# Deferring the mLSTM head-norm tail and the output projection into the next segment's projections

## The chip, the cores and the metric

The kernel runs on the eight cores of one Trainium2 chip. Each core computes one of the eight sequences of the batch on its own, with all the weights, and nothing is exchanged. The metric is the device time of the slowest core, in microseconds (us). TensorE (PE) does the matrix products, ScalarE (ACT) activations and scaled copies, VectorE (DVE) elementwise work and reductions, GpSimd (POOL) and SyncE (SP) start the DMAs.

## The reference

Four layers, each a token mixer and a squared-ReLU MLP, both with a residual scaled by ALPHA and a layer norm behind them. D_MODEL is 1024, the sequence 2048.

```python
def hybrid_mixer(x, w_in, b_gate, w_conv, hn_g, w_pool, pool_scale, w_out):
    u = x @ w_in
    qk = silu(causal_conv(u[..., OFF_Q:OFF_V], w_conv))
    ...
    h = mlstm_chunkwise(q, k, v, i_pre, f_pre).reshape(B, S, 4, 128)
    mu = h.mean(-1, keepdims=True)
    var = square(h - mu).mean(-1, keepdims=True)
    h = ((h - mu) * rsqrt(var + LN_EPS)).reshape(B, S, 512) * hn_g
    y_m = sigmoid(u[..., OFF_O:OFF_P]) * h
    y_p = multiscale_pool(u[..., OFF_P:D_IN], w_pool, pool_scale)
    return concatenate([y_m, y_p], axis=-1) @ w_out

for l in range(4):
    x = layer_norm(ALPHA * x + hybrid_mixer(x, ...), ln1_g[l], ln1_b[l])
    x = layer_norm(ALPHA * x + square(relu(x @ w1)) @ w2, ln2_g[l], ln2_b[l])
```

In the mLSTM, h is num / max(|den|, exp(-m)). The mean and variance of a head can therefore be taken of num, and the division folded into the scale of the norm, which is what both kernels do.

## The kernel before, in words

The activations of a sequence stay on chip, channels on partitions: XF (f32, residual) and XB (bf16, matmul input), each 8 x [128 x 2048]. A layer walks the sequence in four segments of 512 frames (NSEG, s = 0 to 3), then does the MLP in four quarters q of four blocks tb each (ffn1, ffn2). All instructions are written out in one order; a tracker (class Trk) puts a semaphore wait before an instruction wherever it needs the result or the buffer of another. Each engine works strictly in the order written. One rule of the tracker matters here: a PSUM bank that an instruction reads is entered as written (line 103), so two readers of one bank, on whatever engines, also wait for each other.

A segment is a list of phases (lines 817 to 827):

- phase_gates (379): 8 matmuls for the 8 gate rows, an ACT copy to G8, three small SP DMAs through memory. The gate arithmetic is put off as four pieces t0 to t3, run in phase_pool.
- phase_qk (449), for q and then for k: for each head h, main(h) is 8 matmuls, a DVE copy of the halo into UQ (471), an ACT copy of the product into UQ (472), a DVE copy of the new halo (474, waits for the ACT copy), and four DVE operations that build the diagonal matrices DG (478); conv(h) is 4 matmuls with DG on UQ and an ACT Silu. UQ and DG have two buffers each. main(h+1) is written ahead of conv(h).
- phase_o (511): output gate, 32 matmuls and 4 Sigmoids into YM; then phase_ktok, 16 transposes of KT.
- phase_pool (523), phase_v (572): 32 matmuls each, the pooling matmuls, VP and YP.
- phase_mlstm (587): four chunks c of 128 frames. A chunk is: scores on PE into a bank of rot, DVE mask into AT (612), matmuls for the state update, DVE scaling of C (619), ACT copy of C to CB (622), then the output matmuls into bank bO[c] and the denominators into bank 4, then DVE adds to C (635, 637). After the four chunks comes the **tail** (645 to 682): three DVE operations on the denominators; for each chunk a DVE sum (650), an ACT Square into SQ (651), a DVE sum of SQ (652); five small DVE operations; Ln and Exp on ACT (660, 661); two DVE operations (662, 663); 16 ACT copies with scale and bias from PSUM into HN (668); 16 transposes of HN on PE (675); 8 DVE multiplications into YM (680).
- phase_outproj (684): 8 x 8 matmuls of w_out with YM and YP; DVE adds each result to XF (694).

The layer norms are a queue, `side` (789): enqueue_ln adds seven items, ln_a parts 0, 1, 2 (each of parts 0 and 1 is 8 ACT operations into RB and RSQ and 8 matmuls, part 2 is three DVE and two ACT operations) and four ln_b (each 4 DVE and 4 ACT operations over two of the 8 channel blocks). pop_side takes one item at given places: four in phase_pool, four in phase_v, four in phase_outproj, four in each ffn1 block, three in each ffn2 block. Part 0 of ln_a reserves two PSUM banks until part 2, and phase_mlstm first takes items until none is reserved (588). A step that needs a norm drains the queue up to it (841): phase_gates of segment s needs the second norm of the layer before, ffn1 of block tb in each quarter needs the first norm of block tb.

Weights come through a ring of four slots RG, 1 MB each (written out of f32 in DRAM), filled by POOL in the order of `plan` (281). release() starts the fill of the entry four places on, as soon as PE has read the slot. The order of plan for a segment is q, k, o, p, v, wo0, wo1. PSUM banks are taken in rotation by nb(), except in phase_mlstm, which uses banks 0 to 3 for the outputs, 4 for denominators and 5 to 7 in rotation.

Of the kernel before, what the change touches and what calls it, by code (L numbers as in the profile page):

```python
# [17 lines left out]
NSEG = 4  # L18
# [108 lines left out]
def build(depth=4, last_unscaled=True, dbg=None):  # L127
# [18 lines left out]
    with es:  # L146
# [131 lines left out]
        def dve(fn, R, W):  # L278
            T.op("dve", fn, R=R, W=W)

        plan = []
        for l in range(L):
            for s in range(NSEG):
                for kind, c0 in (("q", 0), ("k", 512), ("o", 1544), ("p", 2056), ("v", 1024)):
                    plan.append((kind, w_in_d[l][:, c0:c0 + 512].rearrange("(k p) n -> p k n", p=128), "kn"))
                for i in range(2):
                    plan.append((f"wo{i}", w_out_d[l][:, i * 512:(i + 1) * 512].rearrange("(k p) n -> p k n", p=128), "kn"))
            for q in range(4):
                for i in range(2):
                    c0 = q * 1024 + i * 512  # L290
                    plan.append((f"w1{i}", w_ff1_d[l][:, c0:c0 + 512].rearrange("(k p) n -> p k n", p=128), "kn"))
                for i in range(2):
                    r0 = q * 1024 + i * 512
                    plan.append((f"w2{i}", w_ff2_d[l][r0:r0 + 512, :].rearrange("(j p) n -> p j n", p=128), "jn"))
# [80 lines left out]
                    R=psk(b), W=[("XB", d, tb) for d in range(dg * 4, dg * 4 + 4)])  # L375

        gate_tails = {}

        def phase_gates(l, s):
            cols = slice(s * SEG, (s + 1) * SEG)  # L380
# [12 lines left out]
            T.dma("sp", d_g[0], gscr_d[l, s], G8[0:8, :], R=[("G8",)], W=[("gscr",)])  # L393
            T.dma("sp", d_g[1], GI[0:16, :], gscr_d[l, s, 0:4, :].rearrange("g (c t) -> (g c) t", t=128), R=[("gscr",)], W=[("GI",)])
            T.dma("sp", d_g[2], GF[0:16, :], gscr_d[l, s, 4:8, :].rearrange("g (c t) -> (g c) t", t=128), R=[("gscr",)], W=[("GF",)])
            def t0():
# [4 lines left out]
                dve(lambda e: e.tensor_tensor(out=GI[:, :], in0=GI[:, :], in1=NA[:, :], op=ALU.add), R=[("GI",), ("NA",)], W=[("GI",)])
                dve(lambda e: e.tensor_reduce(out=GM[:, 2:3], in_=GI[:, :], axis=AX.X, op=ALU.max), R=[("GI",)], W=[("GM", 2)])
                dve(lambda e: e.tensor_scalar(out=GM[:, 0:1], in0=NA[:, 127:128], scalar1=-1.0, scalar2=None, op0=ALU.mult),
                    R=[("NA",)], W=[("GM", 0)])
                dve(lambda e: e.tensor_tensor(out=GM[:, 1:2], in0=GM[:, 2:3], in1=GM[:, 0:1], op=ALU.add),
                    R=[("GM", 2), ("GM", 0)], W=[("GM", 1)])
# [42 lines left out]
        def phase_qk(l, s, which):  # L449
# [137 lines left out]
        def phase_mlstm(l, s):  # L587
            while reserved:
                pop_side(1)
            scb3 = SCB[:, :].rearrange("p (h c) -> p h c", c=4)  # L590
            bO = [0, 1, 2, 3]
            bX = 4
            rot = [5, 6, 7]
            pX = PS[bX]
            kX = [("PS", bX)]
            ri = 0
            pOs = []
            for c in range(4):
# [35 lines left out]
                else:  # L634
# [4 lines left out]
            def smv(i):  # L639
                return SM[:, i, :]  # L640

            def smc(i, c):
                return SM[:, i, :].rearrange("p (h c) -> p h c", c=4)[:, :, c]
            DNA, DN, RDN, SUM_, SSQ, MEAN_, EX2, VAR, R2, TT, SS, NBB = range(12)
            dve(lambda e: e.tensor_tensor(out=smv(DNA), in0=pX[:, 0:16], in1=THRT[:, 0:16], op=ALU.max), R=kX + [("THRT",)], W=[("SM", DNA)])
            dve(lambda e: e.scalar_tensor_tensor(out=smv(DN), in0=pX[:, 0:16], scalar=-1.0, in1=smv(DNA), op0=ALU.mult, op1=ALU.max),
                R=kX + [("SM", DNA)], W=[("SM", DN)])
# [7 lines left out]
            dve(lambda e: e.tensor_tensor(out=smv(EX2), in0=smv(MEAN_), in1=smv(MEAN_), op=ALU.mult), R=[("SM", MEAN_)], W=[("SM", EX2)])
            dve(lambda e: e.scalar_tensor_tensor(out=smv(VAR), in0=smv(SSQ), scalar=1.0 / 128, in1=smv(EX2), op0=ALU.mult, op1=ALU.subtract),
                R=[("SM", SSQ), ("SM", EX2)], W=[("SM", VAR)])
            dve(lambda e: e.tensor_tensor(out=smv(R2), in0=smv(RDN), in1=smv(RDN), op=ALU.mult), R=[("SM", RDN)], W=[("SM", R2)])
            dve(lambda e: e.tensor_tensor(out=smv(TT), in0=smv(R2), in1=smv(VAR), op=ALU.mult), R=[("SM", R2), ("SM", VAR)], W=[("SM", TT)])
            act(smv(TT), smv(TT), AF.Ln, R=[("SM", TT)], W=[("SM", TT)], bias=LN_EPS)  # L660
            act(smv(TT), smv(TT), AF.Exp, R=[("SM", TT)], W=[("SM", TT)], scale=-0.5)
            dve(lambda e: e.tensor_tensor(out=smv(SS), in0=smv(TT), in1=smv(RDN), op=ALU.mult), R=[("SM", TT), ("SM", RDN)], W=[("SM", SS)])
            dve(lambda e: e.scalar_tensor_tensor(out=smv(NBB), in0=smv(MEAN_), scalar=-1.0, in1=smv(SS), op0=ALU.mult, op1=ALU.mult),  # L663
                R=[("SM", MEAN_), ("SM", SS)], W=[("SM", NBB)])
            for c in range(4):
                for h in range(4):
                    col = h * 4 + c
                    act(HN[:, c, h, :], pOs[c][:, h, :], AF.Identity, R=psk(bO[c]) + [("SM", SS), ("SM", NBB)], W=[("HN", c)],
                        scale=SM[:, SS, col:col + 1], bias=SM[:, NBB, col:col + 1])
            for pr in range(2):  # L670
                bT = rot[pr]
# [145 lines left out]
        for l in range(L):  # L817
            for s in range(NSEG):
# [62 lines left out]
```

How the kernel before makes its waits and increments, by code:

```python
    def _wait(self, e, deps, en):  # L70
        for sid, (sh, v) in deps.items():
            if sid == en:
                if en == "pe" or v > e["cnt"] or os.environ.get("NO_OWN_WAIT"):
                    continue
            if e["seen"].get(sid, 0) >= v:
                continue
            e["eng"].wait_ge(sh, v)
            e["seen"][sid] = v
            self.n_wait += 1
# [21 lines left out]
    def op(self, en, fn, R=(), W=(), inc=True):  # L101
# [4 lines left out]
        ins = fn(e["eng"])  # L106
        if inc:
            ins.then_inc(e["sem"], 1)
            e["cnt"] += 1
# [17 lines left out]
def build(depth=4, last_unscaled=True, dbg=None):  # L127
# [722 lines left out]
                for di in range(4):  # L850
                    d = dg * 4 + di
                    tp(PS[b][:, di * 128:(di + 1) * 128], XF[:, d, tt * 128:(tt + 1) * 128], IDENTF[:, :],
                       R=[("XF", d, tb), ("IDENTF",)], W=psk(b, di * 128, di * 128 + 128), inc=(di == 3))
                if dg == 0:
                    act(xs[:, 0:512], PS[b][:, :], AF.Identity, R=psk(b), W=[("XS", tt % 2)])
                else:
                    dve(lambda e, xs=xs, b=b: e.tensor_copy(out=xs[:, 512:1024], in_=PS[b][:, :]), R=psk(b), W=[("XS", tt % 2)])
            T.dma("sp", d_y[tt % 2], y_d[tt * 128:(tt + 1) * 128, :], xs, R=[("XS", tt % 2)], W=[("Y", tt)])
        for dd in d_y:
            nc.sync.wait_ge(dd["sem"], dd["cnt"])
        build.stats = dict(n_wait=T.n_wait, cnt={k: v["cnt"] for k, v in T.E.items()})
    return nc
```

## Time and profile before

| | |
|---|---|
| three runs | 4264.11, 4265.16 and 4359.22 us, median 4265.16 us |
| the profiled execution, its own time | 4265.47 us |
| its span, slowest core | 4264.3 us (cores 4253.8 to 4264.3) |
| PE busy (matmuls) | 3375.2 us, 79% |
| DVE busy | 1616.0 us, 38% |
| ACT busy | 1591.9 us, 37% |
| mean granted TensorE clock | 0.882 of full speed |

The span is that of one execution, from the first to the last instruction of its slowest core; 1.2 us of the execution's own time lies around it. In rows of a timeline the first number is the start in us from the beginning of the span, the second the duration; in square brackets stands how long the engine had been idle, and what ended that. Equal instructions that follow each other are merged (x16), the duration then being that of the whole row.

### The profile page before, as it was taken

The numbers are of one execution on the slowest core, as the hardware profiler recorded it, in microseconds if no ns is written. First come the engines' busy times: TensorE is split into PE (matmuls) and PEld (weight loads), VectorE is DVE, ScalarE is ACT, GpSimd is POOL, SyncE is SP. The second block draws the span as 40 slices with busy tenths as digits, with TensorE's granted clock in tenths as the row PEclk, the third lists the DMA queues.
The fourth block names the chain that finished last, engine by engine and source line by source line (L and its number), as shares of the span: only waits on it lengthen the run. The fifth ranks groups of instructions, "written<-read, shape, count | busy, mean of one in ns | idle before, by whom it ended". The sixth has DMA issues, their size and how long they took to land.

```text
span 4264.3 us, 50810 instructions; the slowest of 8 cores (4253.8 to 4264.3 us)
## 1 busy us (share of the span) xinstructions
PE 3375.2 (79%) x16067; PEld 1533.7 (36%) x16067; DVE 1616.0 (38%) x3832; ACT 1591.9 (37%) x2652; POOL 156.5 (4%) x205
## 2 busy tenths in 40 slices
PE   5767779998676669999767666999976577699993
PEld 3323334443332233444323232444432233344442
DVE  2344343333435443323353444333244443433344
ACT  2344441113455453111345544211245554421146
POOL 0000000000000000000000000000000000000000
PEclk9878879999887779999978877999997788799996
DMA  6535412222442332222224432122242243122201
GB/s 133 65 45 70 68 22 40 40 40 31 63 60 40 50 60 40 40 40 36 38 45 65 60 55 45 20 40 40 40 63 44 36 70 60 30 40 40 40 1 79
DMA packets 179516, 206.39 MB, mean 48 GB/s; under 512 B 8344, under 2 KB 158648, under 8 KB 179256
## 3 DMA queue, kind: packets, MB, share of 16 engines
q0 software_dynamic: 170816, 184.63, 29.5%
q1 hardware_dynamic: 8440, 18.50, 1.3%
q8 instruction: 138, 2.26, 0.2%
q14 instruction: 122, 1.00, 0.1%
HBM read 379.08 MB, written 8.65 MB: 91 GB/s over the span
## 4 chain that ended last, share of the span: by engine, by line
PE 65%; ACT 14%; DVE 9%; issue 8%; DMA 3%; ACTq 0%; DVEq 0%; POOL 0%; SPq 0%; POOLq 0%
PE PS L265 64%; ACT XB L276 3%; ACT HN L276 3%; ACT XF L276 1%; ACT RB L276 1%; DVE XF L737 1%; DVE XF L736 1%; PE PS L268 1%; DMA GW<-w_in 1%; DVE SM L650 1%; ACT ARENA L276 1%; ACT SQ L276 1%; ACT CB L276 1%; ACT RSQ L276 1%; DMA ARENA<-x 1%
## 5 line engine op out<-in xcount | busy, mean ns | idle before, releaser
L265 PE MATMUL PS<-XB,RG 128*128 128x512 bf16 x6144 | 1387.9, 385 | 12.5 <-ACT HR L276 12.5
L265 PE MATMUL PS<-ARENA,RG 128*128 128x512 bf16 x5120 | 1157.3, 387 | 27.9 <-DVE ARENA L680 16.0
L265 PEld LDWEIGHTS PS<-XB,RG 128*128 128x128 bf16 x6144 | 602.9, 99 | 753.2 <-issue 60.6
L276 ACT ACTIVATE HR<-PS 128x512 bf16<-128x512 f32 x512 | 301.7, 596 | 1249.7 <-PE PS L265 1246.7
L265 PEld LDWEIGHTS PS<-ARENA,RG 128*128 128x128 bf16 x5120 | 506.5, 99 | 668.3 <-issue 93.0
L781 DVE TENSOR_TENSOR XF<-XF,PS 128x512 f32<-128x512 f32 x512 | 323.1, 682 | 565.5 <-PE PS L265 565.5
L759 DVE TENSOR_TENSOR ARENA<-HR 128x512 bf16<-128x512 bf16 x512 | 217.7, 425 | 680.6 <-ACT HR L276 678.6
L276 ACT ACTIVATE ARENA<-PS 128x512 bf16<-128x512 f32 (+1 forms) x400 | 236.1, 597 | 312.4 <-PE PS L265 242.2
L268 PE MATMUL PS<-IDENTB,HN 128*128 128x128 bf16 x256 | 37.4, 301 | 296.3 <-ACT HN L276 296.3
L276 ACT ACTIVATE XB<-XF,PRMT 128x512 bf16<-128x512 f32 x256 | 205.9, 804 | 159.4 <-DVE XF L737 157.9
L265 PE MATMUL PS<-RB,ONESM 128*128 128x512 bf16 x256 | 113.2, 442 | 141.0 <-ACT RB L276 124.1
L737 DVE TENSOR_TENSOR XF<-XF,RSTD 128x512 f32<-128x512 f32 x256 | 177.2, 692 | 50.0 <-ACT RSTD L276 24.1
L276 ACT ACTIVATE XF<-XF,PRMA 128x512 f32<-128x512 f32 x224 | 182.2, 813 | 21.5 <-ACT XB L276 0.8
L276 ACT ACTIVATE RB<-XF 128x512 bf16<-128x512 f32 x256 | 157.8, 616 | 77.8 <-PE PS L265 58.0
L736 DVE TENSOR_TENSOR XF<-XF,MEAN 128x512 f32<-128x512 f32 x256 | 174.9, 683 | 0.0
L265 PE MATMUL PS<-ARENA,DG 128*128 128x512 bf16 x512 | 137.6, 391 | 40.3 <-DVE DG L478 37.0
L276 ACT ACTIVATE RSQ<-XF 128x512 bf16<-128x512 f32 x256 | 157.5, 615 | 0.0
L118 POOL DMA_DIRECT2D RG<-w_in x80 | 70.1, 878 | 1843.5 <-PE PS L265 1696.3
L694 DVE TENSOR_TENSOR XF<-XF,PS 128x512 f32<-128x512 f32 x128 | 86.2, 685 | 126.3 <-PE PS L265 126.3
L268 PEld LDWEIGHTS PS<-IDENTB,HN 128*128 128x128 bf16 x256 | 22.3, 127 | 308.5 <-issue 308.5
L265 PE MATMUL PS<-RSQ,ONESM 128*128 128x512 bf16 x256 | 116.8, 456 | 17.7 <-issue 0.2
L276 ACT ACTIVATE HN<-PS,SM 128x128 bf16<-128x128 f32 x256 | 111.8, 456 | 28.9 <-DVE SM L663 10.4
(127 smaller groups left out, 2266.9 us busy)
## 6 DMA issues: line engine op xcount, KB each, us to landing
RG<-w_in POOLq DMA_DIRECT2D x80, 1024.0 KB, 9.7
RG<-w_ff POOLq DMA_DIRECT2D x64, 1024.0 KB, 10.4
RG<-w_out POOLq DMA_DIRECT2D x32, 1024.0 KB, 8.9
ARENA<-x SPq DMA_DIRECT2D x16, 512.0 KB, 3.5
y<-ARENA SPq DMA_DIRECT2D x16, 512.0 KB, 2.7
WPF<-w_pool SPq DMA_DIRECT2D x4, 256.0 KB, 2.9
gscr<-G SPq DMA_DIRECT2D x16, 16.0 KB
GI<-gscr SPq DMA_DIRECT2D x16, 8.0 KB, 2.5
```

The lines of the kernel that those rows point to most:

```text
L118: e["eng"].dma_start(out=out, in_=in_, **kw).then_inc(ds["sem"], 16)
L265: T.op("pe", lambda e: e.matmul(out, lhsT=lhsT, rhs=rhs, start=start, stop=stop), R=R, W=W, inc=inc)
L268: T.op("pe", lambda e: e.transpose(out=out, in_=in_, identity=ident), R=R, W=W, inc=inc)
L276: T.op("act", lambda e: e.activation(out=out, in_=in_, func=func, **kw), R=R, W=W)
L650: dve(lambda e, c=c: e.tensor_reduce(out=smc(SUM_, c), in_=pOs[c], axis=AX.X, op=ALU.add), R=psk(bO[c]), W=[("SM", SUM_)])
L694: dve(lambda e, m=m, b=b: e.tensor_tensor(out=XF[:, m, cols], in0=XF[:, m, cols], in1=PS[b][:, :], op=ALU.add), R=psk(b) + [("XF", m, s)], ...
L736: dve(lambda e, xf=xf: e.tensor_tensor(out=xf, in0=xf, in1=mean, op=ALU.subtract), R=[("XF", d, tb), ("MEAN", j)], W=[("XF", d, tb)])
L737: dve(lambda e, xf=xf: e.tensor_tensor(out=xf, in0=xf, in1=rstd, op=ALU.mult), R=[("XF", d, tb), ("RSTD", j)], W=[("XF", d, tb)])
L759: dve(lambda e, hr=hr, j=j: e.tensor_tensor(out=H[:, j, cols], in0=hr[:, :], in1=hr[:, :], op=ALU.mult), R=[("HR", j % 2)], W=[("H", j, tb)])
L781: dve(lambda e, m=m, b=b: e.tensor_tensor(out=XF[:, m, cols], in0=XF[:, m, cols], in1=PS[b][:, :], op=ALU.add), R=psk(b) + [("XF", m, tb)] ...
```

## The change

For segments 0 to 2 the tail and the output projection are no longer run behind the chunks, but put into a second queue, side2, as nine pieces: P1 (all the small operations on denominators and statistics), PA(0) and PA(2) (8 ACT operations each), PT(0) and PT(1) (8 transposes and 4 DVE multiplications each), and four pieces of output projection with 16 matmuls and 2 DVE additions each. In the next segment P1 is taken in phase_gates, PA(0), PA(2), PT(0) and PT(1) behind conv(0) to conv(3) of q, and the four outproj pieces behind conv(0) to conv(3) of k. For segment 3 all nine are run at once behind phase_mlstm.

So that the banks come free, the statistics and a plain copy of num into HN (bf16) now stand inside the chunk loop, and the outputs use banks 0 and 1 in turn. PA scales HN in place in SBUF. The denominators are copied to SM (DENR). The plan of weights becomes q, k, wo0, wo1 (of the segment before), o, p, v. The four pop_side of phase_outproj are gone, and enqueue_ln of a segment comes with the last outproj piece, before phase_o of the next one. The slots of wo0 and wo1 are released together afterwards.

```diff
@@ phase_gates, behind the three SP DMAs
+            pop2(1)
@@ phase_qk
                 conv(h)
+                pop2(1)
             release()
@@ phase_mlstm
-            bO = [0, 1, 2, 3]
+            bO = [0, 1, 0, 1]
...
                     dve(... C[:, :, 128:129] += pX[:, 16:20] ...)
+                act(HN[:, c, :, :], pO, AF.Identity, R=psk(bO[c]), W=[("HN", c)])
+                dve(... tensor_reduce(out=smc(SUM_, c), in_=pO ...), R=psk(bO[c]), W=[("SM", SUM_)])
+                act(SQ[:, :, :], pO, AF.Square, R=psk(bO[c]), W=[("SQ",)])
+                dve(... tensor_reduce(out=smc(SSQ, c), in_=SQ ...), R=[("SQ",)], W=[("SM", SSQ)])
-            (645 to 663: denominators, statistics of four chunks, scale and bias)
-            for c in range(4):
-                for h in range(4):
-                    act(HN[:, c, h, :], pOs[c][:, h, :], AF.Identity, ..., scale=SM[SS], bias=SM[NBB])
+            dve(... tensor_copy(out=smv(DENR), in_=pX[:, 0:16]), R=kX, W=[("SM", DENR)])
+            def P1():     # DNA, DN, RDN, MEAN_, EX2, VAR, R2, TT, Ln, Exp, SS, NBB
+            def PA(c0):
+                for c in (c0, c0 + 1):
+                    for h in range(4):
+                        act(HN[:, c, h, :], HN[:, c, h, :], AF.Identity, ..., scale=SM[SS], bias=SM[NBB])
+            def PT(pr):   # 8 transposes of HN, 4 DVE multiplications into YM
+            side2.append(P1)
+            side2.append(lambda: PA(0))
+            side2.append(lambda: PA(2))
+            side2.append(lambda: PT(0))
+            side2.append(lambda: PT(1))
+            for mp in range(4):
+                side2.append(lambda mp=mp: outproj_piece(l, s, mp))
@@ outproj
-            for m in range(8):
+            for m in (2 * mp, 2 * mp + 1):
...
-                if m % 2 == 1:
-                    pop_side(1)
-                if m == 3:
-                    release()
-            release()
+            if mp == 3:
+                op_w["pending"] = op_w.get("pending", 0) + 2
+                enqueue_ln(l, 1, s)
@@ steps
-                steps.append((None, lambda l=l, s=s: phase_o(l, s)))
+                steps.append((None, lambda l=l, s=s: (pop2(100), flush_releases(), phase_o(l, s))))
...
-                steps.append((None, lambda l=l, s=s: (phase_outproj(l, s), enqueue_ln(l, 1, s))))
+                if s == NSEG - 1:
+                    steps.append((None, lambda: (pop2(100), flush_releases())))
```

## Rows read from the trace of the kernel before

**Rows 1.** Engine totals of the page, and who waited for whom (total, times, longest):
```profile
PE 3375.2 (79%) x16067; PEld 1533.7 (36%) x16067; DVE 1616.0 (38%) x3832; ACT 1591.9 (37%) x2652; POOL 156.5 (4%) x205
...
PE PS L268 <- ACT HN L276: 296.3, 64, 14.8
...
PE PS L265 <- ACT RB L276: 124.1, 40, 18.1
...
ACT SQ L276 <- DVE SM L650: 122.6, 64, 3.3
```

**Rows 2.** Timeline of PE, layer 0: end of segment 1, start of segment 2:
```profile
287.47 0.17 PE L265 MATMUL PS<-CB,ARENA 128*128 128x1 bf16 x1
301.82 0.58 PE L268 MATMUL PS<-IDENTB,HN 128*128 128x128 bf16 x4 [14.19 <-ACT HN L276]
...
309.14 16.14 PE L265 MATMUL PS<-ARENA,RG 128*128 128x512 bf16 x64 [0.74 <-DVE ARENA L680]
325.21 1.89 PE L265 MATMUL PS<-XB,GW 128*8 128x512 bf16 x8
327.03 3.63 PE L265 MATMUL PS<-XB,RG 128*128 128x512 bf16 x16
...
337.51 1.02 PE L265 MATMUL PS<-ARENA,DG 128*128 128x512 bf16 x4 [0.81 <-DVE DG L478]
...
341.83 1.03 PE L265 MATMUL PS<-ARENA,DG 128*128 128x512 bf16 x4
```

**Rows 3.** Timeline of DVE, same stretch, the tail of segment 1:
```profile
290.77 0.68 DVE L650 TENSOR_REDUCE SM<-PS 128x4 f32<-128x512 f32 x1
...
292.92 0.68 DVE L650 TENSOR_REDUCE SM<-PS 128x4 f32<-128x512 f32 x1
...
298.13 0.17 DVE L659 TENSOR_TENSOR SM<-SM 128x16 f32<-128x16 f32 x1
...
304.52 2.26 DVE L680 SCALAR_TENSOR_TENSOR ARENA<-PS,PRM2T,ARENA 128x256 bf16<-128x256 bf16 x4 [5.05 <-PE PS L268]
```

**Rows 4.** Timeline of ACT, same stretch: last copies of the tail, gates, q:
```profile
299.57 8.11 ACT L276 ACTIVATE HN<-PS,SM 128x128 bf16<-128x128 f32 x16 [0.65 <-DVE SM L663]
327.20 0.68 ACT L276 ACTIVATE G<-PS,BG 8x512 f32<-8x512 f32 x1 [19.52 <-PE PS L265]
...
331.80 1.28 ACT L276 ACT_TABLE_LOAD   x1
```

**Rows 5.** Between two chunks: PE's last output matmul, DVE's next mask:
```profile
275.69 0.17 PE L265 MATMUL PS<-CB,ARENA 128*128 128x1 bf16 x1
...
276.41 0.69 DVE L612 TENSOR_TENSOR AT<-PS,MASK 128x512 bf16<-128x512 f32 x1 [0.29 <-PE PS L265]
```

**Rows 6.** DVE in phase q of segment 2, halo and DG of head 0:
```profile
329.80 0.17 DVE L474 COPY HALO<-ARENA 128x3 bf16<-128x3 bf16 x1 [3.64 <-ACT ARENA L276]
329.87 0.80 DVE L478 TENSOR_SCALAR DG<-IDENTB,WCVT 128x128 bf16<-128x128 bf16 x4
```

**Rows 7.** Windows (stretch: length, busy of PE, PEld, DVE, ACT, POOL, PE clock, DMA share, GB/s):
```profile
311.00:313.00 2.00, 2.00 (x6) 0.61 (x6) 0.00 (x0) 0.00 (x0) 0.00 (x0) 0.50 0.04 8
313.00:315.00 2.00, 2.00 (x11) 0.94 (x10) 0.69 (x1) 0.00 (x0) 0.00 (x0) 0.99 0.00 0
```

**Rows 8.** Timeline of PE, layer 1, q of segment 1, behind an outproj with norm items:
```profile
1215.05 1.86 PE L265 MATMUL PS<-ARENA,DG 128*128 128x512 bf16 x4 [3.64 <-DVE DG L478]
1216.71 3.62 PE L265 MATMUL PS<-XB,RG 128*128 128x512 bf16 x8
```

**Rows 9.** Norm items on PE: layer 1 phase_mlstm of segment 1, and ffn1 of quarter 0:
```profile
1291.73 0.58 PE L265 MATMUL PS<-RB,ONESM 128*128 128x512 bf16 x1 [8.00 <-ACT RB L276]
...
1668.17 19.09 PE L265 MATMUL PS<-XB,RG 128*128 128x512 bf16 x80 [2.71 <-ACT HR L276]
```

**Rows 10.** Groups of the page: ACT copies of a PSUM bank, and in ln_b:
```profile
L276 ACT ACTIVATE HR<-PS 128x512 bf16<-128x512 f32 x512 | 301.7, 596 | 1249.7 <-PE PS L265 1246.7
...
L276 ACT ACTIVATE XB<-XF,PRMT 128x512 bf16<-128x512 f32 x256 | 205.9, 804 | 159.4 <-DVE XF L737 157.9
```

More of the change, by code:

```diff
@@ L212, in build @@
         SQ = sb("SQ", [128, 4, 128], F32)
-        SM = sb("SM", [128, 12, 16], F32)
+        SM = sb("SM", [128, 13, 16], F32)
         HALO = sb("HALO", [128, 8, 3], BF16)
@@ L281, in build, with _wi, _wo @@
         plan = []
+        def _wi(l, kind, c0):
+            plan.append((kind, w_in_d[l][:, c0:c0 + 512].rearrange("(k p) n -> p k n", p=128), "kn"))
+        def _wo(l):
+            for i in range(2):
+                plan.append((f"wo{i}", w_out_d[l][:, i * 512:(i + 1) * 512].rearrange("(k p) n -> p k n", p=128), "kn"))
         for l in range(L):
             for s in range(NSEG):
[L284 to L287, printed above, removed]
+                _wi(l, "q", 0)
+                _wi(l, "k", 512)
+                if s > 0:
+                    _wo(l)
+                _wi(l, "o", 1544)
+                _wi(l, "p", 2056)
+                _wi(l, "v", 1024)
+            _wo(l)
             for q in range(4):
@@ L377, in build, with pop2 @@
         gate_tails = {}
+        from collections import deque as _dq
+        side2 = _dq()
+        def pop2(n=1):
+            for _ in range(n):
+                if side2:
+                    side2.popleft()()
         def phase_gates(l, s):
@@ L595, in phase_mlstm, with smv, smc @@
             kX = [("PS", bX)]
+            def smv(i):
+                return SM[:, i, :]
+            def smc(i, c):
+                return SM[:, i, :].rearrange("p (h c) -> p h c", c=4)[:, :, c]
+            DNA, DN, RDN, SUM_, SSQ, MEAN_, EX2, VAR, R2, TT, SS, NBB, DENR = range(13)
             ri = 0
@@ L638, in phase_mlstm @@
                         R=kX + [("C",)], W=[("C",)])
[L639 to L647, printed above, removed]
@@ L648, in phase_mlstm @@
-            dve(lambda e: e.reciprocal(out=smv(RDN), in_=smv(DN)), R=[("SM", DN)], W=[("SM", RDN)])
-            for c in range(4):
-                dve(lambda e, c=c: e.tensor_reduce(out=smc(SUM_, c), in_=pOs[c], axis=AX.X, op=ALU.add), R=psk(bO[c]), W=[("SM", SUM_)])
-                act(SQ[:, :, :], pOs[c], AF.Square, R=psk(bO[c]), W=[("SQ",)])
-                dve(lambda e, c=c: e.tensor_reduce(out=smc(SSQ, c), in_=SQ[:, :, :], axis=AX.X, op=ALU.add), R=[("SQ",)], W=[("SM", SSQ)])
-            dve(lambda e: e.tensor_scalar(out=smv(MEAN_), in0=smv(SUM_), scalar1=1.0 / 128, scalar2=None, op0=ALU.mult),
-                R=[("SM", SUM_)], W=[("SM", MEAN_)])
@@ L655, in phase_mlstm @@
[L655 to L664, printed above, removed]
@@ L665, in phase_mlstm @@
-            for c in range(4):
-                for h in range(4):
[L667 to L671, printed above, removed]
+                act(HN[:, c, :, :], pO, AF.Identity, R=psk(bO[c]), W=[("HN", c)])
+                dve(lambda e, c=c, pO=pO: e.tensor_reduce(out=smc(SUM_, c), in_=pO, axis=AX.X, op=ALU.add), R=psk(bO[c]), W=[("SM", SUM_)])
@@ new lines, in phase_mlstm @@
+                act(SQ[:, :, :], pO, AF.Square, R=psk(bO[c]), W=[("SQ",)])
+                dve(lambda e, c=c: e.tensor_reduce(out=smc(SSQ, c), in_=SQ[:, :, :], axis=AX.X, op=ALU.add), R=[("SQ",)], W=[("SM", SSQ)])
+            dve(lambda e: e.tensor_copy(out=smv(DENR), in_=pX[:, 0:16]), R=kX, W=[("SM", DENR)])
+            pieces = []
+            def P1():
+                dve(lambda e: e.tensor_tensor(out=smv(DNA), in0=smv(DENR), in1=THRT[:, 0:16], op=ALU.max), R=[("SM", DENR), ("THRT",)], W=[("SM", DNA)])
+                dve(lambda e: e.scalar_tensor_tensor(out=smv(DN), in0=smv(DENR), scalar=-1.0, in1=smv(DNA), op0=ALU.mult, op1=ALU.max),
+                    R=[("SM", DENR), ("SM", DNA)], W=[("SM", DN)])
+                dve(lambda e: e.reciprocal(out=smv(RDN), in_=smv(DN)), R=[("SM", DN)], W=[("SM", RDN)])
+                dve(lambda e: e.tensor_scalar(out=smv(MEAN_), in0=smv(SUM_), scalar1=1.0 / 128, scalar2=None, op0=ALU.mult),
+                    R=[("SM", SUM_)], W=[("SM", MEAN_)])
+                dve(lambda e: e.tensor_tensor(out=smv(EX2), in0=smv(MEAN_), in1=smv(MEAN_), op=ALU.mult), R=[("SM", MEAN_)], W=[("SM", EX2)])
+                dve(lambda e: e.scalar_tensor_tensor(out=smv(VAR), in0=smv(SSQ), scalar=1.0 / 128, in1=smv(EX2), op0=ALU.mult, op1=ALU.subtract),
+                    R=[("SM", SSQ), ("SM", EX2)], W=[("SM", VAR)])
+                dve(lambda e: e.tensor_tensor(out=smv(R2), in0=smv(RDN), in1=smv(RDN), op=ALU.mult), R=[("SM", RDN)], W=[("SM", R2)])
+                dve(lambda e: e.tensor_tensor(out=smv(TT), in0=smv(R2), in1=smv(VAR), op=ALU.mult), R=[("SM", R2), ("SM", VAR)], W=[("SM", TT)])
+                act(smv(TT), smv(TT), AF.Ln, R=[("SM", TT)], W=[("SM", TT)], bias=LN_EPS)
+                act(smv(TT), smv(TT), AF.Exp, R=[("SM", TT)], W=[("SM", TT)], scale=-0.5)
+                dve(lambda e: e.tensor_tensor(out=smv(SS), in0=smv(TT), in1=smv(RDN), op=ALU.mult), R=[("SM", TT), ("SM", RDN)], W=[("SM", SS)])
+                dve(lambda e: e.scalar_tensor_tensor(out=smv(NBB), in0=smv(MEAN_), scalar=-1.0, in1=smv(SS), op0=ALU.mult, op1=ALU.mult),
+                    R=[("SM", MEAN_), ("SM", SS)], W=[("SM", NBB)])
@@ L672, in phase_mlstm @@
+            def PA(c0):
+                for c in (c0, c0 + 1):
+                    for h in range(4):
+                        col = h * 4 + c
+                        act(HN[:, c, h, :], HN[:, c, h, :], AF.Identity, R=[("HN", c), ("SM", SS), ("SM", NBB)], W=[("HN", c)],
+                            scale=SM[:, SS, col:col + 1], bias=SM[:, NBB, col:col + 1])
+            def PT(pr):
+                bT = nb()
                 pHT = PS[bT][:, :].bitcast(BF16).rearrange("p (c h d) -> p c h d", h=4, d=128)
@@ L682, in phase_mlstm, with outproj_piece @@
                         R=psk(bT) + [("YM", h), ("PRM2T",)], W=[("YM", h)])
-        def phase_outproj(l, s):
+            side2.append(P1)
[5 more added lines that the diff above has]
+                side2.append(lambda mp=mp: outproj_piece(l, s, mp))
+        op_w = {}
+        def outproj_piece(l, s, mp):
             cols = slice(s * SEG, (s + 1) * SEG)
-            Ws = [acquire("wo0"), acquire("wo1")]
-            for m in range(8):
+            if mp == 0:
+                op_w["w"] = [acquire("wo0"), acquire("wo1")]
+            Ws = op_w["w"]
+            for m in (2 * mp, 2 * mp + 1):
                 W, wk = Ws[m // 4]
@@ L695, in phase_outproj, with flush_releases @@
                     R=psk(b) + [("XF", m, s)], W=[("XF", m, s)])
-                if m % 2 == 1:
-                    pop_side(1)
-                if m == 3:
-                    release()
-            release()
+            if mp == 3:
+                op_w["pending"] = op_w.get("pending", 0) + 2
+                enqueue_ln(l, 1, s)
+        def flush_releases():
+            for _ in range(op_w.get("pending", 0)):
+                release()
+            op_w["pending"] = 0
         ln_ctr = [0]
```

## The prediction, made before the changed kernel had run

> **What bounds the kernel now.** I read the totals and the list of waits first, then PE's timeline of one whole segment, then the other engines' over the same stretch. PE is busy 79% of the span, DVE 38%, ACT 37% [rows 1]: PE sets the time, and what can be won is its idle time of some 890 us. The largest single wait of PE is for the HN copies, 296 us in 64 waits [rows 1]; these are 16 tails with four waits each. PE's timeline shows one: the last mLSTM matmul ends at 287.64 (287.47 + 0.17), the first transpose starts at 301.82 behind 14.19 us of idleness, and outproj starts at 309.14 [rows 2]. So a tail holds PE for 309.14 - 287.64 = 21.5 us, 16 times. The three engines' rows show why: four passes of DVE sum, ACT Square, DVE sum at 292.92 - 290.77 = 2.15 us each [rows 3], small operations up to 299.5, 16 ACT copies in 8.11 us [rows 4], transposes and DVE products behind them. Nothing else is written between, so nothing covers it.
>
> Outproj then takes 325.21 - 309.14 = 16.1 us for 64 matmuls [rows 2], where a dense row of 16 takes some 3.46 us (3.63 less the overlap of its end), 0.216 each, 13.8 for 64. The 2.3 us between are the clock: granted 0.50 at 311 to 313 and 0.99 from 313 on [rows 7], 1.2 and then 2.4 GHz, behind a tail in which PE idled.
>
> **Term A, the chunk loop, 16 segments.** Behind each chunk's output matmuls now come ACT copy, DVE sum, ACT Square, DVE sum, all on one PSUM bank. They can't run side by side: a reader counts as a writer, and the trace shows it, ACT's Square waited for the DVE sum of the same bank 64 times [rows 1]. They can't be passed either: the next chunk's mask (612) stands behind the second sum in DVE's order, and PE's output matmuls wait for the mask. Before, the mask starts 0.55 us after the last output matmul (276.41 against 275.69 + 0.17) [rows 5]. After: handover to ACT 0.10 (gates end at 327.10, ACT starts at 327.20) [rows 2, 4], the copy 0.60 (nearest row: a 128x512 copy from PSUM, 596 ns) [rows 10], handover 0.10, one pass 2.15 [rows 3]: the mask starts at 2.95. That is 2.4 us for each of three chunk borders a segment (the fourth chunk has no successor and goes into the terms below): 48 x 2.4 = **+115 us**. Two output banks instead of four cost nothing, since the readers of chunk c are through before chunk c+1 begins. Bounds: 2.0 us if the handovers overlap (96), 3.0 if every one takes 0.2 more (144).
>
> **Term B, twelve deferred tails.** I count from the end E of the last mLSTM matmul to conv(0) of k in the next segment. Before: 341.83 - 287.64 = 54.2 us [rows 2]. After, all in us behind E:
> - The fourth chunk's statistics end at 2.95. DENR and P1's eight small operations, at 0.23 each (298.13 against 292.92 + 2 x 2.15, four starts) [rows 3], bring DVE to TT at 4.85. From TT's start to usable scale and bias it is 299.57 - 298.13 = 1.44 [rows 3, 4]: 6.3.
> - Meanwhile PE does the gates and main(0), main(1) of q: 1.8 + 3.5 at full clock, about 7.2 with the first 4 us at 1.2 GHz. But the DVE halo copy of head 0 stands behind P1 on DVE, the ACT copy to UQ behind it, and the new halo and DG behind that [rows 6]: 6.3 + 0.2 + 0.6 + 0.1 + 0.8 gives conv(0) at 8.0.
> - ACT then copies head 1 to 8.8, loads the Silu table (1.28 [rows 4]), does Silu to 10.8 and PA(0), eight copies at 8.11/16 = 0.507 [rows 4], to 14.9. Only then comes UQ of head 2 (15.5), its DG, and conv(2) at 16.5; PE was done with main(3) at 13.3. In the same way PA(2) ends at 20.2, UQ of head 3 at 20.8, conv(3) starts at 21.7.
> - PT's DVE products, twice 2.26 [rows 3], stand behind DG of head 3 and before k's first halo copy: 26.2. Then 0.2, 0.6, 0.1 and 0.8 again: conv(0) of k at 28.0. The PE waits of some 3 us in q let the clock fall; that happened behind a wait of 3.64 us, where 8 matmuls took 3.62 [rows 8]. Most of the slow work hides in the next wait; I add 0.5: 28.5.
>
> The output projection follows in k among dense work at 13.8, and the wait of 0.81 before conv(3) [rows 2] is filled by a piece in k. So 28.5 + 13.8 - 0.8 = 41.5 against 54.2, a gain of 12.7: 12 x 12.7 = **-152 us**. Best bound, if ACT and DVE never held PE: gates 1.8, q 10.6, transposes 1.1, two mains 3.5, together 17.0 instead of 28.5, another 138 off. Worst bound: 5 us more a tail for the clock (below), +60.
>
> ScalarE's operands in PA change from PSUM f32 to SBUF bf16, which no row shows; I keep 0.507. The Trainium skill (ScalarE: Activation LUTs, What ACT_TABLE_LOAD costs) gives 186 ns plus 0.833 ns an element and 93 ns for each pointer operand, less 93 ns of overlap, which makes about 0.39 us here. The rows of this same form in PSUM show 0.507, so the trace does not agree at this shape, where each copy waits for the one before; by the page the sum would be 12 x 16 x 0.12 = 23 us lower.
>
> **Term C, the four tails of segment 3.** They still stand in PE's way, but the statistics of three chunks are in term A. HN's scaled copies start at 6.3 instead of 299.57 - 287.64 = 11.9: 4 x 5.6 = **-22 us** (bounds -10, -26).
>
> **Term D, the norm queue.** The four items taken in each outproj are gone. In layer 0 nothing changes: four of pool and four of v take the seven items either way. In layers 1 to 3 the 19 items left of the second norm met 12 slots a segment and meet 8 now. By counting items: segment 1 takes b0 to b3 and part 0, 1, 2, b0 instead of ten items, three of them in phase_mlstm where part 0 made PE wait 8.00 us [rows 9], some 10 us saved; and q of segments 1 and 2 loses the wait of 3.64 with its slow clock [rows 8], 10.7 us for both, since ACT was then still in ln_b; segments 2 and 3 take one item more, +2 each. Against that 8 more items fall into ffn1 of quarter 0. Two of them are parts 0 and 1, 16 matmuls and about 5.5 us of waiting: 9 us; ln_b beside Relu holds PE as at 1668.17, 2.71 us, some 3 [rows 9]. And the last norm isn't finished when ffn1 block 3 needs it: three ln_b at once, 12 ACT operations of 0.80 and b0's before them [rows 10], 13 us plus 1 of clock. Net 26 + 4 - 21 = +9 a layer: **+28 us** (bounds -30 and +75).
>
> The rest is nothing: gate DMAs have 40 us before t0 asks; w of o is filled during k, p some 17 us before its phase, v and the next q later still, and every fill has longer than before or is covered by a phase. P1 uses the table that is loaded. Should the bank of the gates be 4 or 1, they start 2 to 3 us later, seldom, inside the range.
>
> **Sum.** 115 - 152 - 22 + 28 = -31. From the execution's own 4265.5 us this gives **4235 us**, -0.7%; the median of the runs, 4265.2, is the same within its noise. What a measurement here can tell from no change is about 2%, or 85 us, so the likeliest verdict is no change.
>
> **The rivals.**
> - *ACT and DVE hide in q.* For it: before, ACT works 1.2 us of a head's 2.6. Against: the order. Term B would lose up to 138 more: 4097 at the end, some 4140 for most of it. Chance 0.12.
> - *The chunk loop barely notices*, because copy and sums fit in waits that are there (48 x 0.8 = 38 instead of 115): 4158. Against: PE's border of 0.55 us has no room. Chance 0.08.
> - *The clock stays low (slower than before).* A longer chunk loop and a q full of waits keep PE at 1.2 GHz until the outproj pieces. PE's work from conv(0) of q to conv(0) of k is 11.5 us at full clock, 23 at half; the waits of 3.2, 3.3 and 1.4 us swallow 7.9, the rest is 3.6, less the 0.5 counted, and k pays 2 us until it is warm: 5.1 x 12 = +61, 4296. It decides the sign from 31/12 = 2.6 us a segment on. For it: the drop in rows 8 behind one wait of 3.64. Against: my waits are 3.2 to 3.3 and two in number. The Trainium skill (TensorE: Matmul & The Clock Gate, HAM oscillation) describes just this: bursts shorter than the waits between them are re-throttled each time; rows 8 agree for one burst. Chance 0.22.
> - *The norm backlog costs more*, at the top of term D's bounds, 75 instead of 28: 4282. Chance 0.08.
>
> The forecast has 0.50. The range that holds 8 in 10 is 4135 to 4320: below it lies the full hiding, above it the clock with the backlog on top. Faster by over 2% (below 4180): nearly all of the first two rivals and the forecast's edge, 0.22. Slower by over 2% (above 4350): clock and backlog together and more, 0.08. Within 2%: 0.70.
>
> **What would show it.** Right: DVE's mask about 3 us after the chunk's last output matmul, 48 times; PE waits for DG before conv(2) and conv(3) of q with PA ahead on ACT; no wait of 14 us for HN but four of about 9; outproj matmuls at 0.216 each; a wait in ffn1 quarter 0, block 3 in layers 1 to 3. Wrong: chunk borders under 1.5 us, conv(0) of k earlier than 24 us or later than 33 us behind E, or matmuls in q at 0.43 us throughout.

## The result: slower by 1.3%

The changed kernel takes 4319.6 us (median of nine runs). The ratio to the kernel before, measured beside it, is 1.0134 with a 95% interval of 1.0107 to 1.0161, that is 57 us more on 4265. The plain medians of all runs (4319.6 against 4408.7 in that series) say the opposite, because executions in which one die ran at a lower clock are among them; the ratio leaves those out. The forecast was 4235 us, a small gain. The time lies at the very edge of the stated range (4135 to 4320), and the sign is wrong.

Totals of the page and the list of waits after (total, times, longest), the counterpart of [rows 1]:

```profile
PE 3354.3 (78%) x15787; PEld 1539.3 (36%) x16067; DVE 1617.5 (37%) x3848; ACT 1631.1 (38%) x2716; POOL 156.4 (4%) x205
...
PE PS L265 <- DVE AT L640: 192.8, 64, 8.4
...
PE PS L265 <- ACT RB L276: 166.8, 38, 18.1
...
PE PS L265 <- ACT XB L276: 75.9, 42, 5.5
...
PE PS L268 <- ACT HN L276: 51.6, 15, 8.8
```

The big wait is gone: PE waits 51.6 us for HN, not 296.3. Three have come or grown in its place. PE waits 192.8 us for the mask AT, in every one of the 64 chunks, where it had been 59.2 us in 61. It waits 75.9 us for XB, a wait that the list of before doesn't hold. And it waits 43 us more for RB, the input of the norm statistics. The first is term A of the prediction, in the main. The other two belong to term D, the norm queue. No fill of a weight slot stands in PE's list, before or after, so the new order of the plan of weights costs nothing that shows.

To see how much each is worth I cut both PE timelines at the same marks (first gate matmul, first pooling matmul, first matmul with AT, last one with CB, first matmul of ffn1 and of ffn2) and added up each stage over the whole run, in us:

| stage | before | after | difference | forecast |
|---|---|---|---|---|
| chunk loops, 16 (term A) | 219.3 | 334.4 | +115.1 | +115 |
| end of the chunks to the next segment's pooling, 12 (term B, and the q waits of term D) | 1022.5 | 839.0 | -183.5 | -152 - 32 |
| tail of segment 3 and its outproj, 4 (term C) | 150.3 | 131.5 | -18.8 | -22 |
| pool and v, 16 (term D) | 550.0 | 562.8 | +12.8 | -18 |
| ffn1 of quarter 0, 4 (term D) | 286.6 | 415.6 | +129.0 | +78 |
| all else | | | -3.5 | 0 |
| sum | | | +51.1 | -31 |

The sum is the difference of the spans, 4315.4 - 4264.3. The stages of terms A, B and C come within 4 us of the forecast each. The 82 us between -31 and +51 are in the other two stages of term D: 51 in ffn1, 31 in pool and v. Each of the eight cores shows the same division to within a few us.

**Term A** as it looks after, on DVE, on ACT and then on PE, between two chunks of segment 1 of layer 0, the counterpart of [rows 3, 5]:

```profile
277.78 0.16 DVE L665 TENSOR_TENSOR C<-C,PS 128x4 f32<-128x4 f32 x1 [0.49 <-PE PS L265]
278.46 0.69 DVE L668 TENSOR_REDUCE SM<-PS 128x4 f32<-128x512 f32 x1 [0.53 <-ACT HN L276]
279.95 0.69 DVE L670 TENSOR_REDUCE SM<-SQ 128x4 f32<-128x512 f32 x1 [0.79 <-ACT SQ L276]
280.55 0.68 DVE L640 TENSOR_TENSOR AT<-PS,MASK 128x512 bf16<-128x512 f32 x1
```
```profile
277.77 0.60 ACT L276 ACTIVATE HN<-PS 128x512 bf16<-128x512 f32 x1 [1.33 <-PE PS L265]
279.25 0.60 ACT L276 ACTIVATE SQ<-PS 128x512 f32<-128x512 f32 x1 [0.89 <-DVE SM L668]
```
```profile
281.38 0.27 PE L265 MATMUL PS<-ARENA,AT 128*128 128x128 bf16 x1 [2.73 <-DVE AT L640]
```

The four operations take turns, copy, sum, Square, sum, none beside another, and only then comes the mask, 280.55 - 277.77 = 2.78 us behind the start of the copy. From the end of the output matmuls, where 2.95 had been forecast, it is 2.88.

**Term B**, PE between segments 1 and 2 of layer 0, the counterpart of [rows 2], and what ACT does meanwhile:

```profile
292.37 3.57 PE L265 MATMUL PS<-XB,GW 128*8 128x512 bf16 x8 [2.32 <-ACT SQ L276]
...
309.12 1.86 PE L265 MATMUL PS<-ARENA,DG 128*128 128x512 bf16 x4 [3.22 <-DVE DG L498]
...
314.58 0.81 PE L265 MATMUL PS<-ARENA,DG 128*128 128x512 bf16 x3 [2.75 <-DVE DG L498]
...
320.81 1.03 PE L265 MATMUL PS<-ARENA,DG 128*128 128x512 bf16 x4
321.68 3.62 PE L265 MATMUL PS<-ARENA,RG 128*128 128x512 bf16 x16
```
```profile
303.45 4.39 ACT L276 ACTIVATE HN<-HN,SM 128x128 bf16<-128x128 bf16 x8
307.77 1.08 ACT L276 ACTIVATE ARENA<-PS 128x512 bf16<-128x512 f32 x2
308.74 4.39 ACT L276 ACTIVATE HN<-HN,SM 128x128 bf16<-128x128 bf16 x8
```

The chunks end at 290.05. PE waits 3.22 and 2.75 us for DG in q, the two places and nearly the sizes forecast (3.2 and 3.3), each time with eight HN copies ahead of UQ on ACT. At the twelve borders these two waits are 2.6 to 3.3 and 2.8 to 4.2 us. conv(0) of k starts at 320.81, 30.8 us behind the end of the chunks instead of 28.5. Of that 2.3 is the gates' wait for their bank, which the prediction had called seldom; a wait of 2.3 or 3.2 us occurs at 4 of the 12 borders, 11.0 us in all. The mean of conv(0) of k over the twelve is 28.5. Outproj runs at 0.216 us a matmul, the 2.3 us of slow clock in each of the twelve are gone.

**Term D**, PE in ffn1 of quarter 0, layer 1, the counterpart of [rows 9]:

```profile
1627.20 0.38 PE L265 MATMUL PS<-XB,RG 128*128 128x512 bf16 x1 [0.95 <-ACT XB L276]
1628.81 0.38 PE L265 MATMUL PS<-XB,RG 128*128 128x512 bf16 x1 [1.24 <-ACT XB L276]
1633.53 0.58 PE L265 MATMUL PS<-XB,RG 128*128 128x512 bf16 x1 [4.34 <-ACT XB L276]
1635.14 0.59 PE L265 MATMUL PS<-XB,RG 128*128 128x512 bf16 x1 [1.03 <-ACT XB L276]
1639.85 0.59 PE L265 MATMUL PS<-XB,RG 128*128 128x512 bf16 x1 [4.13 <-ACT XB L276]
1641.46 4.00 PE L265 MATMUL PS<-XB,RG 128*128 128x512 bf16 x9 [1.02 <-ACT XB L276]
...
1672.57 0.58 PE L265 MATMUL PS<-XB,RG 128*128 128x512 bf16 x1 [5.53 <-ACT XB L276]
...
1683.74 2.29 PE L265 MATMUL PS<-XB,RG 128*128 128x512 bf16 x5 [1.03 <-ACT XB L276]
```

There are two stalls, not one. The second, 1672.57 to 1683.74, is block 3 waiting for the last norm, the one that was forecast. The first, 1627.20 to 1641.46, is block 2, for which none was. Its norm had been taken out of the queue in time, all four ln_b during block 1, but taking an item only writes its instructions. ACT works them off between its Relus, and block 2's matmuls arrive before it is through. The same stretch on ACT and DVE:

```profile
1626.24 0.81 ACT L276 ACTIVATE XB<-XF,PRMT 128x512 bf16<-128x512 f32 x1 [2.02 <-DVE XF L781]
1627.15 0.81 ACT L276 ACTIVATE XF<-XF,PRMA 128x512 f32<-128x512 f32 x1
...
1629.48 1.06 ACT L276 ACTIVATE HR<-PS 128x512 bf16<-128x512 f32 x2
1632.57 0.81 ACT L276 ACTIVATE XB<-XF,PRMT 128x512 bf16<-128x512 f32 x1 [2.02 <-DVE XF L781]
```
```profile
1630.16 0.91 DVE L803 TENSOR_TENSOR ARENA<-HR 128x512 bf16<-128x512 bf16 x2 [2.62 <-ACT HR L276]
```

An item takes 1632.57 - 1626.24 = 6.3 us there. Only 4.3 of it is work of ACT. In the other 2.0 ACT waits for DVE's XF, which stands behind the squares of H, and those had waited 2.6 us for ACT's Relu, which stands behind the item before. The two engines take turns, and four items last 25 us beside a block of 14 us.

### The profile page after: what moved, and what is told of

It is laid out like the page before. It is cut to its first block, busy times and chain, and to the rows that moved or that the text cites. A ratio compares the mean times of both kernels' runs of the same rounds, so it can differ in the third digit from the quotient of the medians.

```text
span 4315.4 us, 50307 instructions; the slowest of 8 cores (4307.4 to 4315.4 us)
## 1 busy us (share of the span) xinstructions
PE 3354.3 (78%) x15787; PEld 1539.3 (36%) x16067; DVE 1617.5 (37%) x3848; ACT 1631.1 (38%) x2716; POOL 156.4 (4%) x205
## 4 chain that ended last, share of the span: by engine, by line
PE 61%; ACT 15%; DVE 11%; issue 8%; DMA 3%; another core or an unknown queue 2%; ACTq 0%; DVEq 0%; POOL 0%; SPq 0%; POOLq 0%
PE PS L265 60%; ACT HN L276 3%; ACT XB L276 3%; DVE XF L781 2%; ACT ARENA L276 2%; DVE XF L780 1%; PE PS L268 1%; DMA GW<-w_in 1%; DVE SM L668 1%; ACT RB L276 1%; ACT XF L276 1%; ACT CB L276 1%; DMA ARENA<-x 1%; ACT SQ L276 1%
## 5 line engine op out<-in xcount | busy, mean ns | idle before, releaser
L265 PE MATMUL PS<-XB,RG 128*128 128x512 bf16 x6008 | 1408.0, 390 | 91.0 <-ACT XB L276 75.9
L265 PE MATMUL PS<-ARENA,RG 128*128 128x512 bf16 x5018 | 1123.4, 381 | 22.5 <-DVE MEAN L765 6.8
L265 PE MATMUL PS<-ARENA,AT 128*128 128x128 bf16 x256 | 65.8, 264 | 192.8 <-DVE AT L640 192.8
L276 ACT ACTIVATE HN<-HN,SM 128x128 bf16<-128x128 bf16 x256 | 122.1, 490 | 21.0 <-DVE SM L689 2.8
L265 PE MATMUL PS<-RG,XB 128*128 128x512 bf16 x505 | 121.8, 396 | 0.8 <-issue 0.3
```

Of the source, the lines that this page charges most:

```text
L265: T.op("pe", lambda e: e.matmul(out, lhsT=lhsT, rhs=rhs, start=start, stop=stop), R=R, W=W, inc=inc)
L276: T.op("act", lambda e: e.activation(out=out, in_=in_, func=func, **kw), R=R, W=W)
```

## The experiments

**1. The lost slots alone, in the kernel before.** Edit of before.py, phase_outproj:

```diff
-                if m % 2 == 1:
-                    pop_side(1)
```


> The kernel before, with nothing changed but the four pop_side of phase_outproj taken out. Theory N (the lost norm slots are what the sum mis-sized): ffn1 of quarter 0 grows from 71.7 to about 114 us in each of layers 1 to 3 (+129), pool and v +13, and q of segments 1 and 2 loses its waits behind ln_b (-32): about 4375 us, +110 on before. Rival M (the growth in ffn1 comes from the deferral itself, the norm being queued a phase later, and not from the slots): within 25 us of before, ffn1 of quarter 0 at 72 us.

Ratio 1.0291 (1.0271 to 1.0311); the profiled execution took 4387.9 us. ffn1 of quarter 0 goes from 286.6 to 417.1 us in all, +43.2, +43.7 and +43.6 in layers 1 to 3 and 0.0 in layer 0; pool and v +9.9; the stretch from chunks to pooling -23.5, against -32 expected. The wait for XB is that of the changed kernel, from a kernel in which nothing is deferred:

```profile
PE PS L265 <- ACT XB L276: 76.0, 42, 5.5
```

Theory N holds, rival M falls. Four queue slots a segment, which read like a detail of the diff, cost the kernel before 2.9%.

**2. The slots back in the changed kernel.**

```diff
+            pop_side(1)
             if mp == 3:
```


> The changed kernel with one pop_side put back behind each outproj piece. Theory N: the queue is again empty at ffn1, which falls back to 72 us in quarter 0 (-129), pool and v -13, k hardly longer since ACT has some 1.5 us to spare a head: 4170 to 4200 us, faster than before by about 2%. Rival M: no more than 20 us off the changed kernel, 4295 or above.

4200.7 us, the profiled execution 4201.3, 64 us under before. ffn1 of quarter 0 is back at 288.3, pool and v at 550.2, and the queue costs 24 us in q and k, where term B's stage is now 863.0. The wait for RB is back at its old size, and that for XB has left the list:

```profile
PE PS L265 <- ACT RB L276: 125.4, 40, 18.1
```

**3. No deferral.** The kernel of 2, plan of weights as before, and all nine pieces at once behind phase_mlstm in each segment:

```diff
-                if s == NSEG - 1:
-                    steps.append((None, lambda: (pop2(100), flush_releases())))
+                steps.append((None, lambda: (pop2(100), flush_releases())))
```


> The changed kernel with the slots put back and all nine pieces run at once behind phase_mlstm in every segment, plan of weights as before: what is left of the change is the statistics in the chunk loop and the scaled copies from SBUF. By the measured parts: chunk loop +113, tails 16 x -4.7 = -75: about 4303 us, +38 on before. Against a_slots it gives the worth of the deferral alone, which should be some 125 us. If the deferral were worthless beside its stalls in q (rival), it would be equal to a_slots.

4307.4 us. Against 2 the border stage grows by 104.1 us and nothing else by more than about 2: deferring is worth some 105 us, 9 a segment, where 125 had been expected. The order of the plan of weights goes back with it; its share is not taken apart. The statistics in the chunk loop, without deferral, cost 42 us net, as the parts said (38).

**4. Statistics one chunk late.** In the changed kernel; the HN copy of chunk c stays where it was, the sum and the Square of c-1 stand behind the CB copy of chunk c, the second sum behind the additions to C:

```diff
                     act(CB[:, :, :], C[:, :, :], AF.Identity, ...)
+                if c > 0:
+                    SUMC(c - 1)
+                    SQC(c - 1)
...
                     dve(... C[:, :, 128:129] += pX[:, 16:20] ...)
-                (HN copy, sum, Square, sum of chunk c)
+                if c > 0:
+                    SSQC(c - 1)
+                if c < 3:
+                    HNC(c)
+            HNC(3); SUMC(3); SQC(3); SSQC(3)
```


> The changed kernel with the statistics of a chunk written one chunk later, into the time in which DVE waits for the CB copy: only the HN copy stays at the border. If the chunk border is long because the mask stands behind the two sums in DVE's order (my term A), a border falls from 6.2 us to some 4.6 and the kernel by 48 x 1.6 = 77 us, to about 4240. If ACT and DVE simply have too much work in the loop (rival), less than 25 us.

Ratio to before 0.9898 (0.9865 to 0.9931). The chunk loops fall from 334.4 to 230.6 us, -103.8, more than expected. DVE at a border:

```profile
272.24 0.68 DVE L652 TENSOR_TENSOR AT<-PS,MASK 128x512 bf16<-128x512 f32 x1
272.83 0.69 DVE L659 TENSOR_TENSOR C<-C,SCB 128x516 f32<-128x516 f32 x1
273.44 0.68 DVE L631 TENSOR_REDUCE SM<-PS 128x4 f32<-128x512 f32 x1
274.47 0.69 DVE L678 TENSOR_TENSOR C<-C,PS 128x512 f32<-128x512 f32 x1 [0.35 <-ACT CB L276]
275.65 0.16 DVE L680 TENSOR_TENSOR C<-C,PS 128x4 f32<-128x4 f32 x1 [0.49 <-PE PS L265]
275.75 0.69 DVE L637 TENSOR_REDUCE SM<-SQ 128x4 f32<-128x512 f32 x1
```

The first sum fills the wait for CB, of which 0.35 us is left, and mask follows mask after 4.12 us (268.12 to 272.24), against 6.18 in the changed kernel and 3.93 before. The same work in the same loop costs 11 us in all instead of 115. What was dear was its place, not its amount.

**5. PA on DVE.** In the changed kernel:

```diff
-                        act(HN[:, c, h, :], HN[:, c, h, :], AF.Identity, ..., scale=SM[:, SS, col], bias=SM[:, NBB, col])
+                        dve(lambda e: e.tensor_scalar(out=HN[:, c, h, :], in0=HN[:, c, h, :], scalar1=SM[:, SS, col],
+                                                      scalar2=SM[:, NBB, col], op0=ALU.mult, op1=ALU.add), ...)
```


> The changed kernel with the sixteen scaled copies of PA on DVE instead of ACT, nothing else. If PE waits in q because UQ of heads 2 and 3 stands behind PA on ACT (the order of term B), a DVE operation of about 0.28 us for a 0.55 us one on ACT, off UQ's path, brings conv(3) some 4 us earlier in each of 12 segments (-49), and the four tails of segment 3 lose 4.3 us each (-17): about 4250 us. If the waits come from elsewhere (halo copies behind P1, the clock), less than 20 us beyond the 17 of segment 3.

4272.7 us, 47 less than the changed kernel instead of 66. The border stage loses 44.4 us on core 4 (49 expected; the mean of the eight cores is 40.4), so the order on ACT is a large part of what holds q. The four tails of segment 3 lose 4.8, not 17. The first reason is the DVE operation (this row of core 7, the next of core 4):

```profile
297.83 3.06 DVE L696 TENSOR_SCALAR HN<-HN,SM 128x128 bf16<-128x128 bf16 x8
```

0.38 us each, not 0.28. The second is that the products of PT now stand behind all of PA on the same engine. PE waits 2.08 us for them before outproj of segment 3, layer 1, in place of 1.33 with PA on ACT:

```profile
1544.59 16.92 PE L265 MATMUL PS<-ARENA,RG 128*128 128x512 bf16 x64 [2.08 <-DVE ARENA L710]
```

The third is that outproj itself takes 16.92 us there instead of 15.86: the granted clock stays at 0.50, the lower level, for some 5.5 us from its start, in the changed kernel for some 4.

**6. Slots and late statistics together.**

> Both repairs together: the norm slots back and the statistics a chunk late. They act in different stretches (ffn1, pool and k against the chunk loop), so they should add: 4200 - 104 = 4097 us, 4% under before. If they meet (rival: ACT or DVE becomes the bound somewhere once both waits are gone), 4120 or more.

Ratio 0.9594 (0.9552 to 0.9635), 4094.6 us. Against 2 the chunk loops lose 105.0 us and no other stage changes by more than 2: the two repairs add.

**7. All three together.**

> All three: the norm slots back, the statistics a chunk late, and PA on DVE. If a_padve gives 66 us alone it should give most of it here: 4035 to 4060 us. If q is bound by DVE's own order once PA is there, 4080 or more.

Ratio **0.9475** (0.9434 to 0.9516), 4044.7 us, 5% under before. This is the version that beats both. PA on DVE gives another 49 us in the border stage (46.5 in the mean of the cores), as in 5.

**8. Late statistics, no deferral.**

> No deferral: a_nodefer with the statistics a chunk late, the tail at once in every segment. By the parts, 4307 - 104 = 4203 us, under before by 61: what the chunk loop can take of the tail for nothing. Against a_late_slots it gives the worth of the deferral in this setting, again some 105 us; if the deferral is worth less than 60 us once the loop is short, 4160 or below.

Ratio 0.9846 (0.9804 to 0.9889), 4202.3 us, as expected to a microsecond. So the chunk loop can take the statistics for almost nothing, and some 63 us are won without deferring. Deferral on top is worth 4202.3 - 4094.6 = 108 us.

**9. P1 later.** The kernel of 7, P1 taken behind conv(0) of q instead of in phase_gates:

```diff
                 conv(h)
+                if which == "q" and h == 0:
+                    pop2(1)
                 pop2(1)
```


> The kernel with all three repairs (a_late_slots_padve), P1 moved from phase_gates to behind conv(0) of q, just ahead of PA(0). Theory of term B: conv(0) of q waits for the halo copies behind P1 on DVE, but the first matmuls at 1.2 GHz reach it at 7.2 us anyway, so only about 1 us a segment is won there, and the later P1 gives it back before conv(2): 4035 to 4055 us, no change. If P1 in phase_gates were what holds q (rival), conv(0) would start 2 us or more earlier and the time fall by 25 us or more, below 4020.

Ratio 0.9633 (0.9591 to 0.9674), 4110.6 us in the profiled execution, 66 slower than 7: both theories miss. ACT in q of segment 2:

```profile
292.62 1.28 ACT L276 ACT_TABLE_LOAD   x1 [0.16 <-PE PS L265]
293.92 0.60 ACT L276 ACTIVATE ARENA<-PS 128x512 bf16<-128x512 f32 x1
295.20 1.28 ACT L276 ACT_TABLE_LOAD   x1 [0.69 <-DVE SM L705]
296.49 0.52 ACT L276 ACTIVATE SM<-SM 128x16 f32<-128x16 f32 x2
301.33 0.60 ACT L276 ACTIVATE ARENA<-PS 128x512 bf16<-128x512 f32 x1 [4.31 <-DVE ARENA L490]
301.95 1.28 ACT L276 ACT_TABLE_LOAD   x1
```

Ln and Exp now stand between two Silus and need their own table, and Silu needs its table back. The group row counts 71 loads, against 47 in every other kernel here: two more in each of 12 segments.

```profile
L276 ACT ACT_TABLE_LOAD x71 | 91.1, 1283 | 41.7 <-PE PS L265 35.0 <-DVE SM L705 5.9
```

The border stage is 64.1 us longer than in 7, 5.3 a segment; two loads are 2.6. At this border conv(0) of q starts as long behind the chunks as in 7, 10.4 us. What grows is the wait before conv(2), here and then in 7:

```profile
302.68 1.86 PE L265 MATMUL PS<-ARENA,DG 128*128 128x512 bf16 x4 [5.82 <-DVE DG L497]
```
```profile
291.52 1.23 PE L265 MATMUL PS<-ARENA,DG 128*128 128x512 bf16 x4 [1.14 <-DVE DG L498]
```

The load at 295.20 stands on the path to it, ahead of P1's Ln; the one at 301.95 stands behind the copy of head 2 to UQ and is not on it. P1's operations themselves come later too, and how much of the 5.3 is the loads' doing was not taken apart. The Trainium skill (ScalarE: Activation LUTs, Table sets: the hidden batching unit) says to do all of one set before going to the next; this run agrees, with 1283 ns a load. The changed kernel had obeyed it by putting P1 into phase_gates, where the table of Ln and Exp is still loaded.

## Why the prediction was wrong

**The step that failed is term D, the norm queue**, put at +28 and measured at about +115: ffn1 and pool with v together +142, the waits gone from q some -27 (what term B's stage won beyond its own -152 is 31.5; run 1 shows -23.5 for that part alone). The items were counted rightly: 19 left of the second norm, 8 slots in place of 12, 8 items more in ffn1. What failed were two prices.

- *ffn1, +26 forecast, +43 measured a layer, 51 us in all.* The prediction asked which item is taken when, and found only block 3 in want of its norm. It should have asked when ACT is done. Block 1 has four ln_b, eight ACT operations of some 0.8 us to XB and eight to XF, beside its own Relus, and ACT and DVE by turns need 25 us for them; PE reaches block 2's first matmuls long before that, and waits for XB from 1626.3 to 1641.5. The prediction had that kind of stall at 3 us (the 2.71 of [rows 9]), since in the row it read the next block didn't need the result, only a Relu behind it. It is 12.7 us of idleness a layer. The stall of block 3 is as forecast, 12.6 against 13. Of the rest, the matmuls of ffn1 are 6.4 us longer at the lower clock behind all these waits, where 1 was counted, parts 0 and 1 cost 14 instead of 9, and the 3.2 us of waits for HR that stood there before are gone.
- *Pool and v, -6 forecast, +4 measured a layer, 31 us in all.* The 10 us off segment 1 came (-8.7, -8.0, -8.8). Segments 2 and 3 came at +4 and +8 instead of +2 each. By the order of the shifted queue ln_a's parts now stand behind ln_b items on ACT, and PE waits 9 us for RB in each of these segments instead of 3 to 4. In segment 3 ln_b also stands in the last slots of v, and the waits for VP and the first mask are some 8 us instead of 6.

**Term A was right** in mechanism and size: 115 against 115 (2.25 us at the border shown, 6.18 - 3.93, and 2.4 in the mean). The mask does stand behind the second sum in DVE's order; run 4 moved nothing but the order and got 104 of the 115 back.

**Term B was right** in its chain and nearly in its size: waits of 3.22 and 2.75 us before conv(2) and conv(3), PA ahead on ACT, clock at half in the matmuls behind the first wait (4 in 1.86 us). Run 5 confirms the cause. Its gain is 183.5 less the 23.5 that run 1 has too, 160 us or 13.3 a segment, against 12.7. The 9 us a segment of run 3 are not to be held against these 12.7: in run 3 the tails are shorter already (4.7 us each, term C), and ln_b items stand in k (24 us in run 2). On PA's copies the row beat the page: the Trainium skill's formula (ScalarE: Activation LUTs, What ACT_TABLE_LOAD costs) gave an estimate of 0.39 us, the rows of PSUM 0.507, the trace 4.39 / 8 = 0.55.

**Term C was right**: -4.7 a tail against -5.6; sixteen copies at 0.55 instead of 0.507 are 0.7 of the difference.

**The rivals.** That q hides everything, and that the chunk loop barely notices, are both refuted by the stage table, the second for the order as it was written (run 4 shows that another order has it). The slow clock all through q did not come: 8 matmuls of main(3) take 1.89 us, full speed, and only stretches behind waits are slow (the granted clock is 0.50 at 309 to 312 and 0.57 at 315 to 318, 1.00 at 300 to 306 and from 321 on). The norm backlog at the top of its bounds came, and beyond: it was priced at +75, measured at about +115, and given 0.08. It was also the case that decided the sign, which the prediction looked for in the clock. With terms A to C at -59, anything over 59 from the queue makes the kernel slower.

## What to carry to other kernels

When work is moved, look at what else was riding on its place. The four slots of side work that hung on outproj cost 115 us in the changed kernel (run 2), more than the 105 that deferring it wins with them in place. A queue of side work is paid where its results are needed, so price it by when the engines that work it off are through, their waits for each other included, and not by when its items are taken. Work added to a serial loop costs its full length at the border between two rounds, and next to nothing one round later in a wait that is there anyway. And before an activation is moved, count table loads: between two of another set it brings two.

## What the runs showed of the hardware, unexpected

- A DVE tensor_scalar on 128x128 bf16 in SBUF with two per-partition operands takes 0.38 us from one to the next where each waits for the one before (3.06 for 8), against 0.55 for the same on ACT (4.39 for 8). The one with a single per-partition operand and independent outputs, DG, takes 0.16 (0.73 for 4, less the end of the last).
- ACT's scaled copy is no shorter from SBUF in bf16 than from PSUM in f32: 0.490 us mean against 0.456, 0.55 against 0.507 from start to start.
